# Experts' rows gathered from two fp32r parts, a sixteenth place for weights, and a reordered first attention block

### Which function is being tuned?

```python
# first block, all float32; c_q, c_kv, k_r, q_s, k_s, v_s come from rmsnorm(h) @ w_in
q = (rmsnorm(c_q, g_cq) @ w_uq).reshape(b, s, 8, 96)          # 64 plain, 32 roped
kv = (rmsnorm(c_kv, g_ckv) @ w_ukv).reshape(b, s, 8, 128)
# softmax heads: w = softmax(causal scores), o_m = w @ v
# stick-breaking heads:
z = einsum('bhqd,bhkd->bhqk', qs, k_sb) * 64 ** -0.5
log_not = where(strict, log_sigmoid(-z), 0.0)
after = cumsum(log_not, axis=3, reverse=True) - log_not
log_a = where(strict, log_sigmoid(z) + after, -inf)
o_s = exp(log_a) @ v_sb
h = h + concat([rmsnorm(o_m), rmsnorm(o_s)]) @ w_o

u = rmsnorm(h, g_moe)                                         # 256 x 1024
top_logit, top_e = top_k(u @ w_router + b_router, 4)          # of 32 experts
gate = softmax(top_logit)
for e in range(32):                                           # rows xs routed to expert e
    hh = xs @ w_gu[e] + b_gu[e]                               # 1024 -> 2048
    act = clamped_swiglu(hh)
    y[rows] += gate * (act @ w_dn[e] + b_dn[e])               # 1024 -> 1024
h = h + y
```

### What was edited?

The normalized rows are written as two fp32r parts (`uhi` by ScalarE, `ulo` by VectorE, 512 columns at a time) into the buffer for split weights. The selection of rows reads both parts, takes four experts at once for the first four experts too, and comes whole ahead of the first up projection; ScalarE writes the result for all of them. Since `u` is then free from the end of the attention block, it is a sixteenth place: load 6 of expert 1 goes there, load 7 goes to the place that load 6 had, and the eleven places in turn carry one load less ahead of the experts. In the attention block the queries and the keys' roped columns are done ahead of the sums for the second half of the queries. These sums and the exponential behind them go by groups of four heads, and the rest of them comes between the score masks. The up projection of the queries starts on a half split weight, and the transposes of the stick-breaking heads' output go between the last value products. Left out of the diff are semaphore declarations, the rarely run extra rounds of the experts, and one weight split that ScalarE does earlier, and VectorE earlier too, behind the experts.

```diff
         S = [x.bitcast(F32) for x in Sr]
+        junk_m = ar(2048, 1024)
+        uhi, ulo = (Wf[:, 2048 * i:2048 * i + 2048].rearrange("p (t d) -> p t d", t=2) for i in range(2))
         GTr = [Wf[:, 4096 + 512 * i:4608 + 512 * i].rearrange("p (e t) -> p e t", e=2) for i in range(2)]
...
         places = [ring[:, i, :] for i in range(NSLOT)] + [ar(12288 + 2048 * i, 2048) for i in range(3)] + [ar(0, 2048)]
-        places += [ar(4096, 2048), ar(6144, 2048), ar(8192, 2048)]
+        places += [ar(4096, 2048), ar(6144, 2048), ar(8192, 2048), u[:, :, :].rearrange("p t d -> p (t d)")]
         loads, count, held = [], [0] * len(places), {}
...
         load_gu(0, 6, place=13)
-        for k in range(2, 6):
+        for k in (2, 3):
             load_gu(1, k)
-        load_gu(1, 6, place=12)
+        load_gu(1, 6, place=15)
+        for k in (4, 5):
+            load_gu(1, k)
+        load_gu(1, 7, place=12)
         load_gu(0, 7, place=14)
-        load_gu(1, 7)
         for x in range(1, NE):
...
                 pair_free[s] = (s_pair, n_pair)
+        pair_free[14] = BK.filled(U_gath[NE // 4 - 1, 3])
         pair_free[15] = BK.filled(U_y[1][1])
...
+        def pairs_of(x, a):
+            return x.rearrange("p (r i) k -> p r i k", r=2)[:, :, 2 * a:2 * a + 2, :]
...
                     e.wait_ge(*BK.filled(U_l[1]))
+                elif i == 15:
+                    e.wait_ge(*BK.filled(U_mT[1]))
                 elif i >= NSLOT:
...
             parts("c", U_cT, xin[0], 5, lambda k: col("g_cq", k) if k < 3 else col("g_ckv", k - 3))
-            split(10)
+            e.wait_ge(*pair_free[8])
+            e.wait_ge(s_land[loads[SPL[10]][2]], 16 * loads[SPL[10]][4])
+            e.activation(halved(10)[0][:, 0], loads[SPL[10]][0][:, 0], ACT.Copy).then_inc(s_hi10, 1)
+            e.activation(halved(10)[0][:, 1], loads[SPL[10]][0][:, 1], ACT.Copy).then_inc(s_hi, 1)
             for t in range(2):
...
                                  ACT.Copy).then_inc(taken[uses[i][0]], 1)
-            e.wait_ge(sticks, 2)
-            e.activation(L[:, 1024:3072], L[:, 1024:3072], ACT.Exp).then_inc(weights, 1)
+            for a in range(2):
+                e.wait_ge(sticks, 2 + a)
+                e.activation(pairs_of(L1, a), pairs_of(L1, a), ACT.Exp).then_inc(weights, 1)
             split(13)
...
             e.wait_ge(*h_o(0, 1))
-            e.activation(u[:, 0, :], h[:, 0, :], ACT.Square, accum_out=ss[:, 0:1]).then_inc(squares.sem, 1)
+            e.activation(junk_m, h[:, 0, :], ACT.Square, accum_out=ss[:, 0:1]).then_inc(squares.sem, 1)
             root("moe", 0, 0, 1)
...
+            def rows_hi(t, c):
+                e.wait_ge(s_scale, t + 1)
+                e.activation(uhi[:, t, c], h[:, t, c], ACT.Copy, scale=rs[:, t:t + 1]).then_inc(s_uhi, 1)
+            rows_hi(0, slice(0, 512))
             e.wait_ge(*h_o(1, 1))
-            e.activation(u[:, 1, :], h[:, 1, :], ACT.Square, accum_out=ss[:, 1:2]).then_inc(squares.sem, 1)
+            e.activation(junk_m, h[:, 1, :], ACT.Square, accum_out=ss[:, 1:2]).then_inc(squares.sem, 1)
             e.wait_ge(*BK.filled(U_uT[1][0]))
             root("moe", 1, 1, 1)
+            rows_hi(0, slice(512, 1024))
+            rows_hi(1, slice(0, 512))
+            rows_hi(1, slice(512, 1024))
             prime(ACT.Exp)
-            e.wait_ge(s_topd, 1)
-            e.activation(e8, e8, ACT.Exp).then_inc(s_tope, 1)
...
+            for i in range(4):
+                gather(0, i)
+            e.wait_ge(s_topd, 1)
+            e.activation(e8, e8, ACT.Exp).then_inc(s_tope, 1)
             gates(0)
...
+            def stick_end_pairs(a, ready):
+                e.wait_ge(*ready)
+                e.tensor_tensor(pairs_of(L1, a), pairs_of(L1, a), pairs_of(Z1, a), ALU.add).then_inc(sticks, 1)
...
             stick_end(0, summed)
-            split(10)
+            hi, lo = halved(10)
+            e.wait_ge(s_hi10, 1)
+            e.tensor_tensor(lo[:, 0], loads[SPL[10]][0][:, 0], hi[:, 0].bitcast(F32), ALU.subtract).then_inc(s_lo10, 1)
+            e.wait_ge(s_hi, 11)
+            e.tensor_tensor(lo[:, 1], loads[SPL[10]][0][:, 1], hi[:, 1].bitcast(F32), ALU.subtract).then_inc(s_lo, 1)
             above = stick_above(1)
...
             rope(prow[:, :, 640:656], prow[:, :, 656:672], cs[:, 0], cs[:, 1], rk[:, 0], rk[:, 1])
-            stick_scans(1, range(4), above)
             for t in range(2):
...
                      bc(cs[:, 1, t].unsqueeze(1), [P, 8, 16]), rp[:, 0, t], rp[:, 1, t], s_qr)
-            summed = stick_scans(1, range(4, 8), above)
             for t in range(2):
                 step(e.tensor_copy(kh[:, t, :, 64:96], bc(prow[:, t, 640:672].unsqueeze(1), [P, 8, 32])))
+            stick_scans(1, (0, 1), above)
+            for t in range(2):
                 for c in range(2):
                     e.tensor_copy(kh[:, t, 4 * c:4 * c + 4, 0:64], src[:, :, 0:64]).then_inc(s_kh, 1)
-            for dst, uses in ((qT, U_hq), (kT, U_hk)):
-                for i in (0, 2):
-                    e.wait_ge(*BK.filled(uses[i]))
-                    e.tensor_copy(dst[0:96, 2 * i:2 * i + 2, :], in_two(uses[i])[0:96]).then_inc(taken[uses[i][0]], 1)
-                if dst is qT:
-                    stick_end(1, summed)
+            def heads_in(dst, uses, i):
+                e.wait_ge(*BK.filled(uses[i]))
+                e.tensor_copy(dst[0:96, 2 * i:2 * i + 2, :], in_two(uses[i])[0:96]).then_inc(taken[uses[i][0]], 1)
+            heads_in(qT, U_hq, 0)
+            heads_in(qT, U_hq, 2)
+            heads_in(kT, U_hk, 0)
+            summed = stick_scans(1, (4, 5), above)
+            heads_in(kT, U_hk, 2)
+            stick_end_pairs(0, summed)
...
                                        op1=ALU.add).then_inc(taken[x[0]], 1)
+            summed = stick_scans(1, (2, 3, 6, 7), above)
+            stick_end_pairs(1, summed)
             for j, x in enumerate(U_m1):
...
-            def rows_out(t):
-                return e.tensor_scalar(u[:, t, :], h[:, t, :], rs[:, t:t + 1], None, ALU.mult)
+            def scaled(t):
+                e.wait_ge(*roots["moe", t])
+                e.reciprocal(rs[:, t:t + 1], rs[:, t:t + 1]).then_inc(s_scale, 1)
+                e.wait_ge(s_scale, t + 1)
+            def rows_lo(t, c, n):
+                e.wait_ge(s_uhi, n)
+                e.scalar_tensor_tensor(out=ulo[:, t, c], in0=h[:, t, c], scalar=rs[:, t:t + 1], in1=uhi[:, t, c].bitcast(F32),
+                                       op0=ALU.mult, op1=ALU.subtract).then_inc(s_ulo, 1)
...
-            over_root("moe", 0, 0, 1)
+            scaled(0)
             turned_out(0)
             turned_out(1)
-            rows_out(0)
+            rows_lo(0, slice(0, 512), 1)
             mean(1, D, squares["moe", 1], "moe")
...
                 if t:
-                    over_root("moe", 1, 1, 1)
+                    scaled(1)
                 e.wait_ge(*BK.filled(U_l[t]))
...
                 e.tensor_reduce(mk[:, t, :], oh[:, t].rearrange("p j e -> p e j"), AX.X, ALU.add).then_inc(s_mk, 1)
-            rows_out(1).then_inc(normed.sem, 1)
+            rows_lo(1, slice(0, 512), 3)
             e.wait_ge(s_mk, 2)
...
-            def gathered(a):
-                c = col0[0] + rows["g_moe"][1]
-                for i in range(2):
-                    x = U_gath[0, 2 * a + i]
-                    e.wait_ge(*BK.filled(x))
-                    e.tensor_tensor(xg[0][:, 4 * i:4 * i + 4, P * a:P * a + P], in_four(x),
-                                    bc(cols[:, c + 4 * i:c + 4 * i + 4].unsqueeze(2), [P, 4, P]),
-                                    ALU.mult).then_inc(taken[x[0]], 1)
             select(0)
+            rows_lo(0, slice(512, 1024), 2)
+            rows_lo(1, slice(512, 1024), 4)
             rows_of(0)
             select(1)
-            gathered(0)
             gates(0)
-            gathered(1)
             for x in range(1, NE):
...
             rows_in(9, (0,), 0, U_uq, xin, 0, 2, 384, 768, cT_ready).then_inc(s_pair, 1)
-            rows_in(10, (1, 2), 0, U_uq, xin, 0, 2, 384, 768, cT_ready)
+            rows_in(10, (1,), 0, U_uq, xin, 0, 2, 384, 768, cT_ready, w_ready=(s_lo10, 1))
+            rows_in(10, (2,), 1, U_uq, xin, 0, 2, 384, 768, cT_ready)
             rows_in(11, (3, 4), 0, U_ukv, xin, 3, 4, 512, 1024, cT_ready)
...
-            def weigh_values(PT_, v, uses, cols_):
+            def weigh_values(PT_, v, uses, cols_, between=None):
                 pt = PT_.rearrange("p (a q) -> p a q", q=P)
...
                     o = ps[:, uses[1][0], hd * 64:hd * 64 + 64]
+                    if between and hd == 6:
+                        between()
                     if hd % 2 == 0:
...
-            weigh_columns(L0, L1, parity, U_wl, lambda c: (weights, 1 + c // 8))
+            weigh_columns(L0, L1, parity, U_wl, lambda c: (weights, 1 if c < 8 else 2 + c % 4 // 2))
             for x in U_v:
...
                 e.wait_ge(*BK.emptied(x))
-            weigh_values(PT, vm, U_mo, U_wm)
```

(52 more changed lines are left out.)

### What does the profiler show before the change?

The page is one execution under the profiler, slowest core; times in us unless marked ns, Lnnn a source line. Parts: engine busy times, 40 slices in busy tenths (PEclk is TensorE's granted clock), DMA queues, the critical chain, the costliest instruction groups (busy, mean ns, idle before and its releaser), DMA issues.

```text
span 1440.7 us, 16785 instructions
## 1 busy us (share of the span) xinstructions
PE 1313.5 (91%) x6993; PEld 740.5 (51%) x6993; DVE 479.3 (33%) x763; ACT 388.4 (27%) x620; POOL 58.2 (4%) x113
## 2 busy tenths in 40 slices
PE   7989999999999989888888889888887999899998
PEld 7878543443334333333332333323223798799986
DVE  5786411110201111111020110111103778677765
ACT  5665112100111001010010100101002756655553
POOL 4001000000000000000000000000000510000000
PEclk9989999999999999999999999999999999899999
DMA  9518599999999999999999999999999973455530
GB/s 342 186 67 310 217 377 418 417 416 416 416 418 419 418 415 417 418 418 417 415 417 418 418 417 416 416 417 418 418 416 390 279 233 123 134 183 176 184 109 30
DMA packets 121901, 480.83 MB, mean 334 GB/s; under 512 B 8480, under 2 KB 43451, under 8 KB 89056
## 3 DMA queue, kind: packets, MB, share of 16 engines
q1 hardware_dynamic: 119360, 474.78, 83.4%
q0 software_dynamic: 2464, 4.95, 1.6%
HBM read 478.38 MB, written 1.31 MB: 333 GB/s over the span
## 4 chain that ended last, share of the span: by engine, by line
PE 57%; DMA 30%; DVE 5%; ACT 4%; issue 1%; SPq 1%; DVEq 0%; ACTq 0%
PE ps L1874 21%; DMA ring<-in_w_dn_dram 16%; PE ps L2231 14%; DMA arena<-in_w_dn_dram 9%; PE ps L2270 7%; PE ps L2202 4%; DMA ring<-in_w_gu_dram 3%; PE ps L2286 2%; DMA arena<-in_w_gu_dram 2%; ACT arena L874 2%; DVE W L1140 1%; PE ps L2242 1%; PE ps L2148 1%; SPq L595 1%; PE ps L2256 1%
## 5 line engine op out<-in xcount | busy, mean ns | idle before, releaser
L2231 PE MATMUL ps<-ring,arena 128*64 128x512 f32 x1488 | 332.6, 597 | 6.0 <-DMA ring<-in_w_gu_dram 5.9
L2231 PEld LDWEIGHTS ps<-ring,arena 128*64 128x64 f32 x1488 | 103.4, 137 | 217.4 <-issue 195.4
L2270 PE MATMUL ps<-ring,arena 128*64 128x512 f32 x712 | 167.9, 600 | 32.5 <-DMA ring<-in_w_dn_dram 32.1
L1874 PE MATMUL ps<-X,W 128*128 128x256 f32 x1560 | 189.1, 283 | 1.8 <-DVE W L1146 1.6
L1874 PEld LDWEIGHTS ps<-X,W 128*128 128x128 f32 x1560 | 187.8, 192 | 3.1 <-DVE W L1146 2.2
L1482 DVE TENSOR_SCALAR arena<-ps 128x512 f32<-128x512 f32 x32 | 22.1, 692 | 490.3 <-PE ps L2231 490.3
L1874 PE MATMUL ps<-W,X 128*128 128x512 f32 (+2 forms) x780 | 172.7, 380 | 7.1 <-DVE W L1140 3.6
L1140 DVE TENSOR_TENSOR W<-ring,W 128x2048 fp32r<-128x2048 f32 (+2 forms) x65 | 146.6, 2257 | 75.9 <-ACT W L717 75.9
L1874 PEld LDWEIGHTS ps<-W,X 128*128 128x128 f32 x780 | 141.6, 188 | 35.9 <-DVE W L1140 6.9
L717 ACT ACTIVATE W<-ring 128x2048 fp32r<-128x2048 f32 (+2 forms) x66 | 124.2, 1881 | 85.8 <-PE ps L1874 85.2
L887 ACT ACTIVATE arena<-arena 128x512 f32<-128x512 f32 x32 | 20.2, 630 | 465.5 <-DVE arena L1482 465.5
(11 more groups left out here) (346 smaller groups left out, 977.5 us busy)
## 6 DMA issues: line engine op xcount, KB each, us to landing
ring<-in_w_gu_dram SPq DMA_DIRECT2D x186, 1024.0 KB, 19.9
ring<-in_w_dn_dram SPq DMA_DIRECT2D x89, 1024.0 KB, 23.6
arena<-in_w_gu_dram SPq DMA_DIRECT2D x70, 1024.0 KB, 19.8
arena<-in_w_dn_dram SPq DMA_DIRECT2D x39, 1024.0 KB, 20.3
ring<-in_w_up_dram SPq DMA_DIRECT2D x22, 1024.0 KB, 5.0
ring<-in_w_in_dram SPq DMA_DIRECT2D x15, 1024.0 KB, 12.2
ring<-in_w_down_dram SPq DMA_DIRECT2D x11, 1024.0 KB, 4.7
ring<-in_w_o_dram SPq DMA_DIRECT2D x4, 1024.0 KB, 4.9
```

The costliest lines, as they stand in the source:

```text
L1874: y = e.matmul(o, l, r, start=start and i == 0, stop=stop and i == 2)
L2231: y = e.matmul(ps[c * 64:c * 64 + 64, use[0], :], xs[:, k, c0:c0 + CAP], w[:, half * D + c * 512:half * D + (c + 1) * 512], start=False, s ...
L2270: y = e.matmul(ps[c * 64:c * 64 + 64, DB, :], a, w[:, kk % 2, c * 512:(c + 1) * 512], start=kk == 0, stop=kk == KD - 1)
```

### How long did it take before?

| | |
|---|---|
| median of three runs (lowest to highest) | 1439.89 us (1439.75 to 1440.48) |
| profiled execution, its own time | 1442.41 us |
| span of its profile | 1440.7 us |
| TensorE matmul busy | 1313.5 us (91%) |
| VectorE busy, ScalarE busy | 479.3 us (33%), 388.4 us (27%) |
| read from HBM | 478.38 MB, 333 GB/s over the span |
| granted TensorE clock, mean | 0.987 of full speed |

### What was expected?

The prediction took weight transfers to bound the kernel from about 200 us to the experts' end, with TensorE's earlier consumption moving the stream: 1439.9 - 2.5 - 3.8 - 3.0 = 1430.6 us, predicted as 1431 us, 1425 to 1437 in eight of ten cases.

### Faster or slower?

The edit hardly moved the run time (-0.27%).

The changed kernel takes 1437.24 us as the median of ten runs (1433.41 to 1440.62), the kernel before 1440.38 us in ten runs beside it (1438.67 to 1442.99). The ratio is 0.9973 with a 95% interval of 0.9961 to 0.9985, that is 3.9 us less, with 2.2 to 5.6 us in the interval (the ratio is that of the means; the two medians alone differ by 3.1 us). The profiled execution took 1437.51 us (span 1435.8 us), 4.9 us less than the profiled one of before, and the shift is complete before the experts end: their last down product ends at 1101.61 us where it ended at 1106.31 us.

What follows compares the result with a forecast made beforehand.

Steps and rivals of the forecast that it cites:

- the place: Weight loads in the gap ahead of the experts: a sixteenth place takes one more load, 1024 KB, saving 2.5 us.
- the selection: Row selection for the first four experts: two passes become one, and the 3.77 us between the up projections go away.
- the first block: First attention block: eight running sums stood on the chain as two times 2.35 us; 3 us of 4.7 us saved.
- the stream of weights sets the end of the experts: From about 200 us to the experts' end, transfers at 417 GB/s without a gap set the time; TensorE has slack.
- the new pass at full clock: Row selection as one pass: 32 matmuls of 256 fp32r columns at 0.121 us each, 3.9 us at full clock.
- its own reason, that half of the gain is lost: Running sums in the first attention block: half the gain probably lost, since VectorE must still do them between the scores.

### Why was the prediction right in its direction and wrong in its size?

The forecast was 9.3 us less, from 2.5 for the place, 3.8 for the selection and 3.0 for the first block, and the measured gain is 3.9 us (2.2 to 5.6). The time of 1437.24 us lies just outside the range of 1425 to 1437 us.

- **That the stream of weights sets the end of the experts held.** It runs at 417 GB/s from 400 to 800 us before and after, and the lead of the stream (what it has moved more than in the kernel before, as time at 417 GB/s) that exists near 210 us is there at 300 us (4.4 and 4.6 us) and as the earlier end of the experts (4.7 us). In seven profiles the lead at 300 us lay within 1.2 us of the earliness of the third expert's up projection. What is left between the two is not explained.
- **The place, 2.5 us forecast, gave nothing.** This is the step that failed: one more load taken once, during the gap, was counted as a lead that lasts. The changed kernel without the place was no slower (1435.25 us), and its stream, 1 MB behind at 160 us, was level at 210 us. The place takes one load, once, and from load 7 of the third expert on each load waits for the same release with and without it: the depth of the turn, eleven, sets the lead again. Left in the turn for all loads, the same place gave a lead of 5.8 us instead of 4.6 us.
- **The selection, 3.8 us forecast, gave 2.0 to 2.4 us.** The pass between the two up projections, 3.77 us, did go, but it had covered the eviction of the first up projection from PSUM, which the second needs. 2.29 us of gap stand there now, so 1.94 us are saved, and up to 0.48 us in the first pass (5.51 to 5.95 us in six profiles of the new pass, 5.99 and 6.11 us in two of the old one). The 3.9 us that the forecast worked out for the new pass at full clock did not come either: the mean granted clock over it was 0.70. With the first block put back to its old order, selection and place together took 2.7 us (1.2 to 4.5) off the time. With other work of 1.4 us moved into that gap TensorE was 1.51 us earlier at the third expert.
- **The first block, 3.0 us forecast, gave about 1 to 2 us on average.** The forecast took 3 us of the 4.7 us of running sums as saved; its own reason, that half of the gain is lost, would have given 2.35 us. Six of the eight sums still stand on the chain of the changed kernel, with 3.54 us. The new order alone took 1439.08 us, 2.0 us less (0.7 to 3.2); undone in the changed kernel it cost 1.2 us (ratio 0.9981 for 0.9973, with overlapping intervals). The forecast also put the cost of a lower clock at nothing: the scores do come earlier, but TensorE then falls to the half clock for 10.2 us over the value products, which are on the chain, in all five profiles of the new order without extra work. With fourteen extra matmuls in the pause the fall was gone, the selection started 2.4 to 2.9 us earlier, the lead rose from 4.6 to 8.6 us, and the kernel took 1433.17 us.
- **The 3.0 us that the profiles seem to show for the first block are chance.** The profile of before had 10.2 us of half clock over its scores, worth 3.33 us, where a profile of another kernel with the same order (the changed kernel with this block put back) had 3.4 us. The 3.06 us by which the profiles before and after differ at the selection come from that, and not from the order of work: against that second profile of the old order the changed kernel's selection is 0.33 us later (149.10 against 148.77 us). With the pause filled it is 2.1 us earlier than in that second profile (146.66 us), or about 2.6 us if the 0.44 us by which it entered the block later is counted: an estimate, from one profile of each, of what the new order is worth where the clock holds. How often the old order falls for 10.2 us and how often for 3.4 us is not known, with two profiles of it.

The main cause of the measured outcome is therefore that TensorE reaches the third expert earlier, through the shorter selection (2.0 to 2.4 us) and the new first block (1.2 to 2.0 us), together 3.2 to 4.4 us against the measured 3.9 us. Of the 5.4 us that are missing from the forecast, 2.5 us are the place that the turn cancels, 1.4 to 1.8 us the eviction that lost its cover, and 1.0 to 1.8 us the first block, with its half clock and the sums that stayed on the chain.

The Trainium skill, "TensorE: Matmul & The Clock Gate", section "Part 1: The HAM clock gate", says that the throttled clock is the default which activity releases, and that the moment of the release at the start of a run of matmuls varies by half a microsecond either way between runs. The traces here show more variation in the middle of a kernel: 10.2 and 3.4 us at the lower clock for one order of work. The section "HAM oscillation — how this bites in real kernels" of the same page of the Trainium skill tells of a kernel whose waits for transfers between groups of matmuls bring the throttle back. In this case TensorE's waits are for ScalarE, of 0.69 and 1.22 us, and with them filled the granted clock is 1.00 from 96 to 104 us in place of 0.72 and 0.50.

### What carries over to other kernels?

An extra buffer that is used once shifts a stream only until the ring that it feeds comes round; to keep a lead, the ring has to be deeper. Before taking work out between two dependent groups of matmuls, look for what it covers: its saving is its length less the wait that was hidden under it. In a stage of short matmuls compare the granted clock of two profiles at the same instructions before a difference of a few microseconds is put down to the order of work.

### What did the runs show of the hardware that was not expected?

Two kernels whose first 88 us agree to within 0.1 us fell to 1.2 GHz at nearly the same moment (about 88 us) and stayed there for 10.2 and 3.4 us. In the changed kernel the clock fell after transposes and scores with waits of 0.69 and 1.22 us between them, and came back only after some 10 us of nearly unbroken short value products; fourteen wide matmuls, 3.5 us, ahead of the same products kept it at 2.4 GHz.
